# Output products on two bank pairs in turn, 11 ring places, and earlier gate weights in a decoder layer

### What does this kernel compute?

```python
h    = x @ w_in[i]                       # q, k, v of 8 heads; u, z of 8 gMLP groups
attn = _dilated_attention(q, k, v.astype(jnp.float32)).astype(x.dtype).reshape(b, s, D_ATTN)
gm   = _chunked_gmlp(u, z, ln_z_g[i], ln_z_b[i], w_s[i], b_s[i])
mix = jnp.concatenate([attn, gm], axis=-1) @ w_o[i]
x = _layernorm(ALPHA * x + mix, ln1_g[i], ln1_b[i])
a = _causal_dwconv(x @ w_ff_a[i], conv_w[i], conv_b[i])
ff = (jax.nn.gelu(a, approximate=False) * (x @ w_ff_b[i])) @ w_ff_down[i]
x = _layernorm(ALPHA * x + ff, ln2_g[i], ln2_b[i])
gate = jax.nn.sigmoid(x @ w_ple_gate[i] + b_ple_gate[i])
ple = gate * (p[i] @ w_ple_in[i])
x = _layernorm(ALPHA * x + ple, ln3_g[i], ln3_b[i])
```

### Which lines change?

The four output products of a window write the bank pairs 4, 6, 4, 6 in turn, where all wrote pair 4. Tile 0 still waits for the last gate bias (`s_gb`) and tile 1 for the last gate product with the embedding (`s_gm`); tiles 2 and 3 wait for the add of the tile two before, not of the one before. The ring has 11 places; with it KEPT goes from 7 to 9, and a window loads 79 chunks instead of 81. In the down part the eight gate weights are ordered at f = 1, 4, ..., 22 of the loop that orders the chunks, where it was 2, 6, ..., 30, and the two transposes at f = 21 and 25, where it was 24 and 28.

```diff
-NR = 9
+NR = 11
...
-    ring = [sb("ring%d" % i, [128, D], BF16, 191 * KB + 2 * KB * i) for i in range(NR)]
+    ring = [sb("ring%d" % i, [128, D], BF16, ((191 if i < 9 else -6) + 2 * i) * KB) for i in range(NR)]
...
+    WO_BANK = (4, 6, 4, 6)
...
                     if f in WO:
                         tt = WO.index(f)
-                        if tt:
-                            pe.wait_ge(s_x1a, 4 * (w + 1) + tt)
+                        if tt >= 2:
+                            pe.wait_ge(s_x1a, 4 * (w + 1) + tt - 1)
                         elif w:
-                            pe.wait_ge(s_gb, 4 * w)
-                        wo(w + 1, tt, 4)
+                            pe.wait_ge(s_gm if tt else s_gb, 4 * w)
+                        wo(w + 1, tt, WO_BANK[tt])
...
-                    add1(w + 1, WO.index(f - 1), 4)
+                    add1(w + 1, WO.index(f - 1), WO_BANK[WO.index(f - 1)])
...
-                if f % 4 == 2 and f < 32 and w < NW - 1:
-                    if f == 2:
+                if f % 3 == 1 and f < 24 and w < NW - 1:
+                    if f == 1:
                         sp.wait_ge(s_wo, 4 * (w + 2))
-                    load_wg(f // 4)
-                if f in (24, 28) and w < NW - 1:
-                    turn(1, w, (f - 24) // 4)
+                    load_wg(f // 3)
+                if f in (21, 25) and w < NW - 1:
+                    turn(1, w, (f - 21) // 4)
```

### Where does the old version spend its time?

The page is one execution under the profiler, slowest core; times in us unless marked ns, Lnnn a source line. Parts: engine busy times, 40 slices in busy tenths (PEclk is TensorE's granted clock), DMA queues, the critical chain, the costliest instruction groups (busy, mean ns, idle before and its releaser), DMA issues.

```text
span 1864.1 us, 35850 instructions; the slowest of 8 cores (1834.8 to 1864.1 us)
## 1 busy us (share of the span) xinstructions
PE 1688.0 (91%) x11208; PEld 790.8 (42%) x11208; DVE 1135.9 (61%) x1502; ACT 848.1 (45%) x1537; POOL 228.5 (12%) x477
## 2 busy tenths in 40 slices
PE   3997999877878899999999999999999999999993
PEld 1443444434554444444444444444444434444441
DVE  2873455646554566478288378468558738837736
ACT  3521335435876554355255255345445525525512
POOL 2432210000110101101001001101010100100001
PEclk9998999989788899999999999999999999999997
DMA  9697867576876446776967967877876786795551
GB/s 266 112 131 132 133 162 152 123 158 142 146 157 191 146 138 175 238 217 161 286 157 203 257 184 222 217 221 210 218 227 217 180 249 193 179 282 151 158 175 45
DMA packets 258085, 340.75 MB, mean 183 GB/s; under 512 B 111856, under 2 KB 139760, under 8 KB 256432
## 3 DMA queue, kind: packets, MB, share of 16 engines
q1 hardware_dynamic: 233808, 298.11, 55.4%
q0 software_dynamic: 11360, 33.00, 12.6%
q10 hardware_dynamic: 12736, 7.34, 1.4%
HBM read 325.63 MB, written 51.77 MB: 202 GB/s over the span
## 4 chain that ended last, share of the span: by engine, by line
PE 60%; DMA 12%; DVE 10%; issue 8%; ACT 6%; SPq 2%; POOL 1%; DVEq 0%; ACTq 0%; POOLq 0%
PE ps L731 23%; PE ps L742 12%; PE ps L705 5%; DMA tape<-wch 5%; PE ps L476 4%; PE ps L657 4%; DMA ring<-tape 3%; PE ps L560 2%; PE ps L472 2%; PE ps L580 2%; PE ps L621 2%; DVE cacc L1298 2%; PE ps L601 2%; DVE cacc L1301 1%; ACT abuf L986 1%
## 5 line engine op out<-in xcount | busy, mean ns | idle before, releaser
L731 PE MATMUL ps<-CC,ring 128*128 128x512 bf16 x2816 | 629.8, 381 | 19.6 <-DVE gT L1318 9.2
L731 PEld LDWEIGHTS ps<-CC,ring 128*128 128x128 bf16 x2816 | 274.7, 98 | 360.9 <-issue 37.7
L742 PE MATMUL ps<-ring,gT 128*128 128x512 bf16 x1408 | 310.7, 379 | 8.6 <-DMA ring<-tape 7.9
L996 ACT ACTIVATE cacc<-cacc 128x512 f32<-128x512 f32 x176 | 110.9, 630 | 312.5 <-DVE cacc L1301 312.5
L742 PEld LDWEIGHTS ps<-ring,gT 128*128 128x128 bf16 x1408 | 135.2, 98 | 181.6 <-issue 26.6
L1298 DVE SCALAR_TENSOR_TENSOR cacc<-abuf,cwb,cacc 128x512 f32<-128x512 f32 x176 | 131.9, 749 | 112.1 <-ACT cacc L989 111.9
L902 ACT ACTIVATE junk<-x,mvr 128x1024 bf16<-128x1024 f32 x96 | 109.6, 1141 | 197.8 <-POOL mvr L1431 197.8
L1318 DVE TENSOR_TENSOR gT<-cacc,ps 128x512 bf16<-128x512 f32 x176 | 120.5, 684 | 72.4 <-ACT cacc L996 64.7
L927 ACT ACTIVATE PT<-ps 128x1024 bf16<-128x1024 f32 (+1 forms) x124 | 122.5, 1012 | 72.0 <-PE ps L560 71.6
L986 ACT COPY abuf<-ps 128x512 f32<-128x512 f32 x176 | 101.8, 578 | 112.7 <-PE ps L731 112.7
L1244 DVE SCALAR_TENSOR_TENSOR x<-x,ps 128x1024 f32<-128x1024 f32 x32 | 37.8, 1219 | 182.7 <-PE ps L742 182.7
(11 more groups left out here) (140 smaller groups left out, 1884.7 us busy)
## 6 DMA issues: line engine op xcount, KB each, us to landing
ring<-tape SPq DMA_DIRECT2D x648, 256.0 KB, 3.9
wog<-tape SPq DMA_DIRECT2D x112, 256.0 KB, 5.7
tape<-wch POOLq DMA_DIRECT2D x84, 256.0 KB, 5.7
x<-x SPq DMA_DIRECT2D x32, 512.0 KB, 5.3
out<-x SPq DMA_DIRECT2D x32, 512.0 KB, 3.1
stage<-xT SPq DMA_DIRECT2D x14, 512.0 KB, 15.5
qkscr<-qst SPq DMA_DIRECT2D x40, 128.0 KB, 4.5
CC<-qkscr SPq DMA_DIRECT2D x8, 512.0 KB, 6.3
```

The source lines that it names most:

```text
L731: ins = pe.matmul(ps[:, 2 * half + f % 2, :], lhsT=ring[m % NR][:, 128 * kc:128 * (kc + 1)], rhs=CC[:, kc, 512 * w:512 * (w + 1)], start=( ...
L742: ins = pe.matmul(ps[:, down_bank(tt) + hf, :], lhsT=gT[:, f, 128 * tt:128 * (tt + 1)], rhs=ring[m % NR][:, 512 * hf:512 * (hf + 1)], star ...
```

### How fast was the old version?

| what | value |
|---|---|
| median of 3 runs | 1872.45 us (1862.31 to 1941.08) |
| the profiled execution's own time | 1865.69 us |
| its span, on the slowest core | 1864.1 us |
| spans of the eight cores | 1834.8 to 1864.1 us |
| mean granted TensorE clock of the cores | 0.963 to 0.971 |
| TensorE (PE) busy | 1688.0 us, 91% |
| VectorE (DVE) busy | 1135.9 us, 61% |
| ScalarE (ACT) busy | 848.1 us, 45% |
| DMA, mean | 183 GB/s, 340.75 MB |

### Did it help?

Run time went down by 1.3%.

The changed kernel took 1845.51 us, the median of 4 runs (1839.99 to 1849.22); the kernel before took 1871.27 us, the median of 3 (1871.86 us with a fourth run, of 1941.08 us). Some runs take some per cent longer, with a lower granted clock on the cores of a die (down to 0.80, against about 0.97 otherwise), and the medians, means and ratios from here on leave them out. The ratio is 0.9874 (95% interval 0.9825 to 0.9923): faster by 1.3%, within 2%.

The account below looks back on a forecast made before the run. The prediction took TensorE to bound the feed-forward windows, so only touched idle time could be won: 3 us for the add plus 6 us for ring chunks, 9 us (0.5%), from about 1870 to 1861 us, range 1846 to 1876 us.

Parts of the forecast that it names:

- TensorE bounds the windows, and of its waits only the touched ones can be won: Eight feed-forward windows: TensorE busy 91% of the span; waits for gT and x adds (9.2 and 8.3 us) stay.
- The output products' waits for the add that empties their banks: Output products: 3.3 us in 7 waits, nearly all removed by a second pair of banks; counted as 3 us.
- The down products' waits for ring chunks: Down part: 7.9 us in 16 waits; lead grows by 1.7 to 3.5 us, so 6 us counted as won.
- Slower by gate weights and transposes in the way of ring chunks: DMA queue: earlier orders hold back ring chunks, 7.9 us of waits treble, 1883 us; over 2% slower: chance 0.02.

Follow-up runs that it names:

- the repeated comparison: The whole change timed again against the kernel before, on another chip, beside 11 places with bank pairs: ratio 0.9904, 1848.57 us.
- in the second: Comparison of bank pairs alone, 11 places alone, earlier gate weights alone and 11 places with 7 chunks kept against the kernel before: 0.9987, 0.9917, 1.0091, 0.9926.
- the third, on another chip than the second: Comparison of 11 places with bank pairs, and of the whole change again, against the kernel before: 0.9890 and 0.9904.

### Why was the prediction right in direction and too small in size?

The main cause of the gain is the two added places of the ring, the row of buffers through which the up and down weights come in chunks of 256 KB. With them alone the kernel took 0.9917 of the time before, and the time from the first up product to the last down product, in which the eight windows lie, fell from 1179.3 to 1169.6 us in the mean of the cores, against 1165.8 us with the whole change. They work by the longer lead of the loads: with the two places but as many chunks loaded as before, the same stretch took 1170.2 us.

- **TensorE bounds the windows, and of its waits only the touched ones can be won: right.** In every kernel and on every core the untouched waits, for the gated activations (gT) and for the adds behind the down products, stayed at 9.1 to 9.3 and 7.9 to 8.4 us.
- **The output products' waits for the add that empties their banks, counted as 3 us: right in mechanism, and seen to pay only together with the ring.** They fell from 3.3 us to nothing. On top of 11 places the second pair of banks shortened the windows by 5.1 us. With 9 places it gave next to nothing (1179.1 against 1179.3 us, and 2.0 us over the timed runs, less than their scatter resolves), while the waits for ring chunks grew from 6.3 to 9.8 us. That TensorE reached the down part sooner and so outran the ring would explain this; it was not tested by itself.
- **The down products' waits for ring chunks, of which 6 of 7.9 us were counted as won: the term that was mis-sized.** The forecast took idle time for the whole cost. Removing the waits shortened the windows by 9.7 us in the mean of the cores, while the idle time that the profile shows for them was 6.3 us. The rest stood in the busy time: with 11 places alone, the same 1408 down products were busy for 306.0 us, where the kernel before had 310.7 us on its slowest core and 309.5 us in the mean of the six cores with all 1408 on record. A product is shown for 379 ns, yet in a stream one starts every 216 ns (3.45 us for 16). So by these figures each wait costs up to 0.16 us more than its idle time, and a delay under 0.16 us shows as no idle at all. The Trainium skill's page "TensorE: Matmul & The Clock Gate", section "Single matmul latency", gives (398 + N) / 2.4 ns for a single matmul, an estimate of 379 ns for 512 columns. The trace agrees, with a median of 379 ns.
- **One core's waits were taken for those of all, while the metric is the slowest core.** With the second pair of banks alone and 9 places, ring waits ran from 4.7 us on one core to 17.5 us on the slowest. Before the change the slowest core also had the longest windows, 1183.3 us in all against a mean of 1179.3. After it, all eight lay within 1164.9 to 1166.4 us, so the slowest gained 17.2 us where the mean gained 13.5. Over the timed runs of the repeated comparison the mean span of the cores fell by 13.9 us and the kernel's time by 18.9. The forecast had no term for this.
- **Slower by gate weights and transposes in the way of ring chunks, the forecast's way to a slower kernel: the mechanism is real, and the longer lead paid for it.** Moved alone, with 9 places, they raised the ring waits from 6.3 to 15.5 us and made the kernel 0.9% slower. The forecast had them treble. With 11 places the same move raised the ring waits from 0.1 to 0.9 and 1.5 us and lengthened the windows by 1 to 3 us, in two executions. If this part of the change does anything, it is a small loss, not a gain.
- **What the first comparison held beyond that was most likely chance.** It gave 0.9874, the repeated one 0.9904, and each lies in the other's interval. The part ahead of the windows, where the work is the same, was 9.4 us shorter in the changed kernel's first profiled execution. Over all eight profiled executions of the seven kernels, the mean start of the first up product ranged from 616.7 to 626.9 us, and it was 617.5 and 622.5 us for one and the same kernel. The kernel before had the latest of them. It took 1871.27 us in the first comparison, the median of only 3 runs; in the second it took 1859.03 us over 23 runs, and in the third, on another chip than the second, 1865.88 us over 10.

The sum of the windows, in means of the cores, is then 9.7 us for the two places, 5.1 us for the second pair of banks on top, less 1.3 to 2.8 us for the earlier gate weights and transposes: 12.0 to 13.5 us. About 5 us come on top because the slowest core sets the time (18.9 less 13.9). That is 17 to 18.5 us, or 0.9 to 1.0% of 1866 us, where the forecast had 9 us. They go with the longer ring: with the two places alone the kernel's time fell by 14.4 us in the mean of the runs and the mean span by 9.4, while with the second pair of banks alone the time fell by 1.4 us and the mean span by 2.0. Why the ring waits fall hardest on some cores was not settled: with the second pair of banks alone most of the cores that reached the windows late waited long, but with the earlier gate weights alone this doesn't show.

### What carries over to other kernels?

In a stretch where the DMA engines are nearly full (here 0.94 to 0.96 busy, against 0.75 in the stretch before it), a ring lives on what was loaded ahead. Here the longer lead was worth 9.1 us and the fewer bytes at most 0.6, and loads ordered in front of the ring's chunks cost 13.2 us. Size a short TensorE wait by the busy time too, and look at all cores, not at the idle time of one. Of several edits made at once, time each alone: here one was worth next to nothing until another was made, and a third, a loss of 0.9% by itself, was hidden by the gain of the first.

### What did the runs show that was not expected?

- Moving eight 256 KB loads and two transposes per window slightly earlier, with nothing added, cost 13.2 us of 1179.3 in the windows; with two more ring places and the second pair of banks the same move cost 1 to 3 us.
- The length of the first 620 us, with the same work in it, differs from core to core by up to 30.3 us within one profiled execution (the first up product started at 601.5 to 631.8 us, in the kernel with the earlier gate weights alone), which is more than the whole gain looked for here.
